# GpSimd takes two of eight channel tiles of the residual update, ScalarE applies their gate

### What does this kernel compute?

```python
x  = x + gt1 * rmsnorm(y_x, g_post_mix[l])                 # behind the mixer
hx = modulate(rmsnorm(x, g_pre_ffn[l]), sh2, sc2)
x  = x + gt2 * rmsnorm(channel_mixer(hx, ...), g_post_ffn[l])   # behind the channel mixer
if update_ctx:                                             # layer 0 only
    h_ctx = h_ctx + cgt1 * rmsnorm(y_c, g_post_mix[l])
    hc    = modulate(rmsnorm(h_ctx, g_pre_ffn[l]), csh2, csc2)
    h_ctx = h_ctx + cgt2 * rmsnorm(channel_mixer(hc, ...), g_post_ffn[l])
```

### What was edited?

In layer 0, behind the mixer (n = 1) and behind the channel mixer (n = 3), VectorE handles tiles 0 to 5 only. ScalarE multiplies tiles 6 and 7 of `y` by their gate, right behind the root; GpSimd multiplies them by `rs` and adds them to `xm`. VectorE, after its own six tiles, waits for GpSimd's two and counts up `x_upd` for them with a one-element memset each. In layer 1 (tiles of 128x256) all eight stay on VectorE.

```diff
+        gtp = view(M, 4608, TOK)
...
+            def postnorm_last(n):                       # GpSimd
+                pool.wait_ge(rs_ready, n // 2 + 1)
+                pool.wait_ge(y_scaled, 4 * (n // 2) + 4)
+                for k in range(KT - 2, KT):
+                    if n > 1 or k > KT - 2:
+                        pool.wait_ge(x_pool, 2 * (n // 2) + k - (KT - 2))
+                    pool.tensor_tensor(gtp, y[:, k, :], rs, ALU.mult).then_inc(pool_t, 1)
+                    pool.wait_ge(pool_t, 2 * (n // 2) + k - (KT - 2) + 1)
+                    pool.tensor_tensor(xm[:, :, k, :], xm[:, :, k, :], gtp.rearrange("p (a b) -> p a b", b=SEQ), ALU.add).then_inc(x_pool, 1)
+
             for head in range(8):
                 mask_bias(0, head)
+            postnorm_last(1)
             pool.wait_ge(x_upd, 8)
...
+            postnorm_last(3)
             for head in range(8):
                 mask_bias(1, head)
...
+            def scale_last(which):                      # ScalarE
+                act.wait_ge(mod_ready, 2)
+                for k in range(KT - 2, KT):
+                    for s in range(2):
+                        c = slice(SEQ * s, SEQ * s + SEQ)
+                        act.activation(y[:, k, c], y[:, k, c], ACT.Copy, scale=am[:, 2 * which + 1, k, s:s + 1]).then_inc(y_scaled, 1)
...
                 norm_root(nn, nq)
+                if l == 0:
+                    for k in (KT - 2, KT - 1):
+                        wait_taken(act, step_of[0, "wout", k])
+                    scale_last(0)
...
                 norm_root(3, TOK)
+                scale_last(1)
...
             def postnorm(n, l, which, N, src):          # VectorE
                 dve.wait_ge(sd_done, n + 1)
-                own.link(dve.reciprocal(rs[:, 0:N], sd[:, 0:N]))
                 if n == 1:
                     dve.wait_ge(x_back, 16)
+                mine = KT if N == SEQ else KT - 2
+                ins = dve.reciprocal(rs[:, 0:N], sd[:, 0:N])
+                if N == SEQ:
+                    own.link(ins)
+                else:
+                    ins.then_inc(rs_ready, 1)
+                    dve.wait_ge(rs_ready, n // 2 + 1)
                 at = {}
-                for k in range(KT + 1):
-                    if k < KT:
+                for k in range(mine + 1):
+                    if k < mine:
...
+                for k in range(mine, KT):
+                    dve.wait_ge(x_pool, 2 * (n // 2) + k - mine + 1)
+                    dve.memset(st[0:1, k - mine, 0:1], 0.0).then_inc(x_upd, 1)
                 pm[0] += 1
```

More of the change, by code:

```diff
@@ L282, in build_program @@
         sq_added = sem("sq_added")
+        rs_ready, x_pool, pool_t = sem("rs_ready"), sem("x_pool"), sem("pool_t")
+        y_scaled = sem("y_scaled")
         scaled, affine, h_split = sem("scaled"), sem("affine"), sem("h_split")
```

### What does the profiler show before the change?

The page is one execution under the profiler, slowest core; times in us unless marked ns, Lnnn a source line. Parts: engine busy times, 40 slices in busy tenths (PEclk is TensorE's granted clock), DMA queues, the critical chain, the costliest instruction groups (busy, mean ns, idle before and its releaser), DMA issues.

```text
span 2328.1 us, 55809 instructions
## 1 busy us (share of the span) xinstructions
PE 2263.9 (97%) x24728; PEld 1646.4 (71%) x24728; DVE 763.9 (33%) x1545; ACT 560.7 (24%) x1090; POOL 48.4 (2%) x63
## 2 busy tenths in 40 slices
PE   7999999999999999989999999999999999999999
PEld 4777877778678877868898985555555555555555
DVE  4465354543732233376647650000000000100002
ACT  4345343323322222234535430000000000000001
POOL 0000010000200000000011000000000000000000
PEclk8999999999999999999999999999999999999999
DMA  6323242324653334213233579999999999999992
GB/s 251 123 109 131 78 154 100 117 108 183 218 195 153 121 146 185 74 49 118 101 128 127 177 298 356 379 405 386 404 383 408 379 415 375 409 386 406 375 419 102
DMA packets 86185, 548.94 MB, mean 236 GB/s; under 512 B 10256, under 2 KB 13456, under 8 KB 25936
## 3 DMA queue, kind: packets, MB, share of 16 engines
q1 hardware_dynamic: 52880, 352.68, 39.5%
q10 hardware_dynamic: 28912, 178.14, 19.6%
q0 software_dynamic: 4176, 14.81, 2.0%
HBM read 529.08 MB, written 16.52 MB: 234 GB/s over the span
## 4 chain that ended last, share of the span: by engine, by line
PE 85%; DVE 9%; ACT 3%; issue 2%; DMA 1%; ACTq 0%; DVEq 0%; SPq 0%
PE S L1762 17%; PE O L1762 13%; PE pp L1433 9%; PE pp L1435 8%; PE pp L1434 8%; PE T L1762 8%; PE S L1433 2%; DVE wsp L967 2%; PE S L1434 2%; PE S L1435 2%; PE T L1433 2%; PE T L1434 2%; PE T L1435 2%; PE pp L1468 2%; PE T L1564 1%
## 5 line engine op out<-in xcount | busy, mean ns | idle before, releaser
L1762 PE MATMUL S<-slabs,M 128*32 128x256 f32 x7168 | 471.1, 380 | 0.0
L967 DVE TENSOR_TENSOR wsp<-raw,wsp 128x1024 fp32r<-128x1024 f32 (+3 forms) x248 | 264.2, 1086 | 323.4 <-ACT wsp L631 322.2
L1762 PEld LDWEIGHTS S<-slabs,M 128*32 128x32 f32 x7168 | 228.2, 110 | 154.3 <-issue 9.6
L1433 PE MATMUL pp<-hx,wsp 128*128 128x512 f32 (+1 forms) x800 | 284.9, 356 | 20.6 <-DVE M L1178 4.7
L1762 PE MATMUL O<-slabs,M 128*32 128x256 f32 x5376 | 294.7, 379 | 0.0
L1388 DVE TENSOR_TENSOR M<-M,S 128x256 f32<-128x256 f32 x56 | 23.6, 421 | 814.7 <-ACT M L918 814.7
L1434 PE MATMUL pp<-hx,wsp 128*128 128x512 f32 (+1 forms) x800 | 277.3, 347 | 0.0
L1435 PE MATMUL pp<-hx,wsp 128*128 128x512 f32 (+1 forms) x800 | 277.2, 346 | 0.0
L1762 PE MATMUL T<-slabs,M 128*32 128x256 f32 x3584 | 276.2, 380 | 0.0
L1762 PEld LDWEIGHTS O<-slabs,M 128*32 128x32 f32 x5376 | 173.2, 110 | 114.9 <-issue 1.3
L631 ACT ACTIVATE wsp<-raw 128x1024 fp32r<-128x1024 f32 (+3 forms) x248 | 224.1, 935 | 29.0 <-PE pp L1435 19.7
(11 more groups left out here) (243 smaller groups left out, 2356.2 us busy)
## 6 DMA issues: line engine op xcount, KB each, us to landing
slabs<-in_w_moe SPq DMA_DIRECT2D x175, 1024.0 KB, 9.1
slabs<-in_w_moe ACTq DMA_DIRECT2D x161, 1024.0 KB, 9.3
raw<-in_w_main SPq DMA_DIRECT2D x84, 1024.0 KB, 5.1
M<-in_w_main SPq DMA_DIRECT2D x40, 1024.0 KB, 4.9
raw<-in_w_br SPq DMA_DIRECT2D x24, 512.0 KB, 3.6
xm<-in_w_main SPq DMA_DIRECT2D x8, 1024.0 KB, 5.0
raw<-in_w_dn SPq DMA_DIRECT2D x8, 768.0 KB, 4.1
moe_rows<-M POOLq DMA_DIRECT2D x14, 384.0 KB, 9.5
```

What stands on the lines that cost most here:

```text
L967: dve.tensor_tensor(wsp[:, slot, 1, 0:w], raw[:, rslot, half * w:half * w + w], wsp[:, slot, 0, 0:w], ALU.subtract).then_inc(lo_done, 1)
L1433: mm(dst, w_hi, x_hi, start=first, stop=False)
L1762: ins = mm(banks[g // 2][32 * c:32 * c + 32, 256 * (g % 2):256 * (g % 2) + 256], x(k, g), slab_e[i % RAW_E][:, 1024 * k + 256 * c:1024 * k ...
```

### How fast was the old version?

| | before |
|---|---|
| median of three runs | 2330.68 us (2328.62 to 2333.52) |
| the profiled execution's own time | 2329.97 us |
| its span in the profile | 2328.1 us |
| TensorE busy | 2263.9 us (97%) |
| VectorE busy | 763.9 us (33%) |
| ScalarE busy | 560.7 us (24%) |
| GpSimd busy | 48.4 us (2%) |
| mean granted TensorE clock | 0.993 of full speed |

### Did it help?

About level: a run takes 0.29% more time than it did.

| | before | changed |
|---|---|---|
| median | 2329.41 us | 2335.2 us |
| range of ten runs each | 2326.62 to 2333.52 us | 2333.73 to 2338.29 us |
| ratio, 95% interval | | 1.0029 (1.0021 to 1.0037) |
| span of the profiled execution | 2328.1 us | 2333.0 us |
| from root to root, behind the mixer | 17.29 us | 21.15 us |

The kernel became slower: the ratio of the runs is 1.0029, and the two medians lie 5.8 us (0.25%) apart. The prediction counted from 2330.68 us, the median of three runs; over ten runs it is 2329.41. "From root to root" is the stretch from ScalarE's root ahead of the update of the stream to its next root, the one of the norm that follows; it holds all that the change touches. The two stretches grew by 3.86 and 3.82 us, 7.7 us together, inside the interval of the ratio (4.9 to 8.6 us).

What follows compares the result with a forecast made beforehand. The prediction took a chain over several engines (VectorE's reciprocal and tiles, ScalarE's squares, TensorE's sums) to set the end. A gain of 1.1 us at two places, 2.2 us off 2330.68, gave 2328.5 us, range 2325.5 to 2332.0.

Steps and rivals of the forecast that it cites:

- The sum: Behind the mixer and again behind the channel mixer, sums ending near 597.2 instead of 598.28 us: gain 2 x 1.1 = 2.2 us.
- VectorE's 0.60 and 0.79 us: VectorE's update: a multiply and two adds, 1.39 us a tile, so two tiles fewer take away 2.78 us.
- the strongest way to a slower kernel: At both places GpSimd and VectorE disturb each other in SBUF: 3.1 us lost twice, 2336.9 us; chance of slower 0.05.
- half as long again: VectorE's six tiles, at each place, slowed by GpSimd in SBUF: 4.2 us more.
- ScalarE's scalings: Four scalings beside VectorE's reciprocal, from 581.70 us, ending before 585.09, so they cost nothing.
- GpSimd's four operations: Beside VectorE's six tiles, 1.55 us each, 6.2 us and gaps, ending about 591.8, before VectorE's sixth tile at 593.57.
- the end does bunch: Tiles 5, 6 and 7 released together, last sum near 597.2 us; little of 2.78 us survives, gain 1.1 us.

### Why was the prediction wrong?

The prediction was a gain of 2.2 us, 2328.5 us, within 2325.5 to 2332.0; measured were 2335.2 us against 2329.41, a ratio of 1.0029.

**The main cause: GpSimd's reads of SBUF hold VectorE up.** Each full-size GpSimd operation (128x512, two inputs in SBUF) costs VectorE 1.04 us on average, and there are four at each of the two places. VectorE's update of six tiles takes 8.45 us with GpSimd's steps cut to one element each, 12.60 us when it has two tiles. Handing over two tiles saved VectorE 2.80 us and cost it 4.15 us. With GpSimd multiplying into a scratch tile beside the unchanged eight tiles, nothing handed over, the kernel took 2335.48 us, as slow as the changed one; with GpSimd filling that tile by memsets instead, for longer, VectorE lost nothing, and the stretch from ScalarE's root ahead of the update to its next root stayed at 17.29 us.

The account of one place, from root to root, behind the mixer. The tail is the time from VectorE's last add to the next root. The 8.45 and the 3.85 us were measured behind the channel mixer, with GpSimd's steps cut to one element; the run with more filler matmuls also had a tail of 3.85 us, behind the mixer itself:

| step | us | from |
|---|---|---|
| two tiles fewer on VectorE | -2.80 | 11.25 to 8.45, GpSimd's work taken out |
| VectorE held up by four GpSimd operations | +4.15 | 8.45 to 12.60 |
| the sums of the last tiles in one row | +1.91 | tail 1.94 to 3.85, granted clock 1.00 |
| the sums at a lowered clock | +0.59 | tail 3.85 to 4.44 |
| sum | +3.85 | measured 17.29 to 21.15: +3.86 |

**The step that failed.** The sum put what GpSimd's work costs VectorE at nothing. It took VectorE's 0.60 and 0.79 us from a stretch in which GpSimd stood still and let VectorE end its sixth tile 8.46 us after its first multiply. Measured were 12.60 us. The case was named as the strongest way to a slower kernel (4.2 us more at each place, 3.1 us lost twice, 2336.9 us), and the runs came near it: 4.15 us and 3.86 us, 0.59 of it from the lowered clock. That the size fits is luck, since "half as long again" was worked out from no row. What was wrong was to leave the term out of the sum and to give it 5 chances in 100.

**The trace of the kernel before would have shown it.** GpSimd adds masks there in operations of the same form. The timeline around one pair of them:

```profile
336.20 3.52 POOL L588 TENSOR_TENSOR M<-M,cmask 128x512 f32<-128x512 f32 x2 [32.38 <-DMA M<-in_rpb_rows]
336.62 1.96 DVE L967 TENSOR_TENSOR wsp<-raw,wsp 128x1024 fp32r<-128x1024 f32 x1 [2.17 <-ACT wsp L631]
338.50 0.68 DVE L1213 SCALAR_TENSOR_TENSOR xm<-M,pp 128x512 f32<-128x512 f32 x1
```

The subtraction with two inputs in SBUF took 1.96 us, against a median of 1.22 us of its line (168 of whose 248 operations have this shape). The operation at 338.50, one input of which lies in PSUM (pp), took 0.68 us beside the same GpSimd work, no more than the 0.69 us that is the longest of its line. GpSimd is held up too: five of its sixteen mask additions took 1.99 to 2.26 us, each begun while such a subtraction was running, and the other eleven 1.28 to 1.33.

Two full-size inputs aren't needed for it. In the same trace VectorE scales the attention's probabilities, with one full-size input in SBUF and one column of factors; alone that takes 0.49 us, and it took 1.30 to 1.38 us the three times that it began while a mask addition ran. One of the three, and one without an addition beside it:

```profile
1214.16 1.99 POOL L588 TENSOR_TENSOR M<-M,cmask 128x512 f32<-128x512 f32 x1 [0.22 <-DMA M<-in_rpb_rows]
...
1215.13 1.30 DVE L1120 TENSOR_SCALAR M<-M,st 128x512 f32<-128x512 f32 x1
...
1216.54 0.49 DVE L1120 TENSOR_SCALAR M<-M,st 128x512 f32<-128x512 f32 x1
```

The Trainium skill, SBUF — State Buffer, section Who interferes with whom, states that a VectorE instruction with two SBUF inputs contends with a GpSimd instruction that reads SBUF, not with one that only writes. The Trainium skill, SBUF — State Buffer, section Summary: rules for kernel authors, says of such a pair that the second one to issue blocks until the first finishes. The runs agree: 1.04 us lost for each reading operation, nothing beside memsets, and three of the VectorE operations behind the mixer ended 0.28 to 0.55 us after the GpSimd operation that they met.

**What was right.** ScalarE's scalings were free: 1.69 us, done at 582.72, before the reciprocal ended. GpSimd's four operations took 6.2 us as foreseen (584.65 to 590.84), and nobody waited for their results. That this length came out is in part luck: the 1.55 us behind it is a mean over the mask additions, of which five had met a VectorE operation; one alone takes 1.28 to 1.33 us, and here the four took 1.72, 1.59, 1.33 and 1.32. And the end does bunch: tiles 5 to 7 are released together, their sums stand in a row, and of 2.80 us only little would have come through. With GpSimd's steps cut to one element the stretch was 16.41 us, a gain of 0.88 us, where 1.1 was predicted.

**What was not foreseen: the clock.** While VectorE was held up, TensorE did next to nothing from 586.5 to 590.4 us, and from 590.4 to 595.0 us its granted clock was 0.50, 1.2 GHz instead of 2.4. The tail was 4.44 us there, and 3.85 in the two runs in which the sums ran at 1.00: 0.59 us. More filler matmuls (45 instead of 28) kept the clock at 1.00 behind the mixer and gave back 0.56 us there; behind the channel mixer it fell all the same.

**What the total leaves open.** The two stretches lost 7.7 us, the medians 5.8, the two profiled spans 4.9. The rest of the program isn't that constant: from the root that ends the second stretch to the end it took 1303.5 us in the profile before, 1301.3 in the changed one, and 1301.1 to 1306.5 in the four variants, whose work there is the same. The interval of the ratio, 4.9 to 8.6 us, holds the 7.7. Which instructions make this scatter wasn't looked into.

### What carries over to other kernels?

Before giving VectorE's work to GpSimd, look at where both sets of inputs lie: VectorE's operations with two inputs in SBUF didn't run side by side with GpSimd's that read SBUF, and here each GpSimd operation of 1.3 to 1.7 us cost VectorE 1.04 us. A scaling with one full-size input was held up too (1.30 us instead of 0.49), so one input is no assurance. The work moved must be worth more to VectorE than that (here 0.70 us per GpSimd operation, 2.80 us over four), or run while VectorE isn't the bottleneck, or while it has an input in PSUM (here one such operation kept its pace, 0.68 us). Look in the trace for a place where the two engines already overlap, and take durations from there, not from a stretch in which one of them is idle; and see what stands behind the shortened work, since here a tail of sums took back 1.91 of 2.80 us.

### What did the runs show of the hardware that was not expected?

- GpSimd's additions and multiplications (128x512, from SBUF) hold VectorE's operations with two SBUF inputs up, each by 1.04 us on average; memsets of GpSimd, 6.94 us of them, don't.
- VectorE's scaling with one full-size SBUF input and a column of factors is held up as well: 1.30 to 1.38 us instead of 0.49, in the trace of the kernel before.
- The granted clock fell from 1.00 to 0.50 in the middle of the norm's sums, after a stretch in which TensorE had been idle (0.15 us of work in 3.90). With one tile left to GpSimd it was 0.69 in 588.8 to 593.0 us and 0.50 in 593.0 to 597.0 us, and the tail was 5.18 us, where it was 3.85 at the place with no tile left to GpSimd and a clock of 1.00. So a hold-up on VectorE of 2 us came with another 1.3 us on TensorE.
